# One transformer layer with expert lookup: two of three prompt tiles go through output, memory attention and queries beside the expert stream

## The edit

Group `front` shrinks to tile 0. A new group `mid` holds tiles 1 and 2; its pieces are put at the head of each `background()`, at pairs 0 to 45, and everything that was in the background stands behind it, at later pairs (`SAMPLE_AT = 46`). The buffer of 8,192 words that the weights of a background group go through is treated as two halves, each reloaded as soon as its last reader is done; `mid`, `back` and the sample's last part (`tail`) use them in turn. Tile 3's attention units are now one pair apart instead of two. The final norms of tiles 0 and 1 move two and three heads later.

```diff
-FINAL_SQUARES = {PAIR_AT[n, 1]: t for t, n in enumerate((17, 18, 26))}
-FINAL_NORMS = {PAIR_AT[n, 5]: t for t, n in enumerate((17, 18, 26))}
-SAMPLE_HEADS_AT = 27
+FINAL_SQUARES = {PAIR_AT[n, 1]: t for t, n in enumerate((19, 21, 26))}
+FINAL_NORMS = {PAIR_AT[n, 5]: t for t, n in enumerate((19, 21, 26))}
+SAMPLE_HEADS_AT = 28
...
-KEYS_AT, VALUES_AT, KIND_DONE = (14, 54), (41, 67), (51, 73)
-STATE_AT = 75
-OUT_AT = {PT - 1: 91, PT: 95}
-QUERIES_AT = 106
-UNITS_AT = 113
-MEM_OUT_AT = {PT - 1: 126, PT: 189}
-EXPERT_AT = {PT - 1: 134, PT: 196}
-MEM_KEYS_AT = (150, 162)
-MEM_VALUES_AT = (176, 184)
+SCORES_FROM = {ROUTED[1, 0] - 1: 47, ROUTED[3, 0] - 1: 175, ROUTED[SAMPLE, 0] - 1: 223}
+SAMPLE_AT = 46
+PAGES_AT = 51
+KEYS_AT, VALUES_AT, KIND_DONE = (61, 97), (83, 110), (93, 116)
+STATE_AT = 117
+BACK_OUT = 131
+MEM_KEYS_AT = 173
+MEM_VALUES_AT = MEM_KEYS_AT + 22
+SAMPLE_ROWS = MEM_VALUES_AT + 10
...
+        front = Group(1, (0,), 4)
+        mid = Group(2, (1, 2), 2, (0, 1))
+        back = Group(3, (3, SAMPLE), 2, (1, 0))
+        tail = Group(4, (3, SAMPLE), 2, (0, 1))
+        front_wq = base.part(RING_AT, KC * D).take(KC, D)
+        front_w_mq = base.part(RING_AT, KC * 512).take(KC, 512)
...
+        LOADS = [["mid out", "mid mq", "mid wq", "back out", "back mo", "back wq", "keys", "values", "last wq"],
+                 ["front mo", "mid out", "mid mo", "mid wq", "back out", "back mq", "back wq", "keys", "values",
+                  "last mo", "last wq"]]
+
+        def load_in(r, name):
+            return bank_in[r], 16 * (LOADS[r].index(name) + 1)
...
+            halves = [slice(0, 512), slice(512, 1024)]
             sp.wait_ge(out_done, 2 * len(front.tiles))
-            sp.dma_start(front.w_mq, w_mq).then_inc(mq_in, 16)
-            sp.dma_start(front.wq[:, 4:8, :], wq[:, 4:8, :]).then_inc(wq_in, 16)
+            sp.dma_start(front_w_mq, w_mq).then_inc(w_out_in, 16)
+            sp.dma_start(front_wq[:, 4:8, :], wq[:, 4:8, :]).then_inc(wq_in, 16)
             sp.wait_ge(mkv_done, 4)
-            sp.dma_start(w_mo, w_mo_rows).then_inc(mo_in, 16)
+            load_half(1, w_mo_rows)
             for n in range(4):
                 sp.wait_ge(mkv_ready, n + 1)
                 buf, name, t = (mk, "p_mem_k", n) if n < 2 else (mv, "p_mem_v", n - 2)
                 sp.dma_start(out[name][0, 0, t * P:(t + 1) * P].rearrange("m h d -> m (h d)"),
                              buf[:, t, :]).then_inc(y_stored, 16)
             sp.wait_ge(qm_done, HM)
-            sp.dma_start(front.wq[:, 0:4, :], wq[:, 0:4, :]).then_inc(wq_in, 16)
-            sp.wait_ge(qp_done, H)
+            sp.dma_start(front_wq[:, 0:4, :], wq[:, 0:4, :]).then_inc(wq_in, 16)
+            load_half(mid.home[0], w_out[:, :, halves[0]])
+            sp.wait_ge(mo_done, 2)
+            load_half(mid.home[1], w_out[:, :, halves[1]])
+            sp.wait_ge(out_done, 4)
+            load_half(mid.home[0], w_mq)
+            sp.wait_ge(out_done, 6)
+            load_half(mid.home[1], w_mo_rows)
+            sp.wait_ge(qm_done, 2 * HM)
+            load_half(mid.home[0], wq[:, :, halves[0]])
+            sp.wait_ge(mo_done, 6)
+            load_half(mid.home[1], wq[:, :, halves[1]])
+            sp.wait_ge(ps_done, 4 * 3)
...
+            def output_piece(grp, t, half, part):
                 R = rows_of(t)
-                pe.wait_ge(w_out_in, 16 * (KC if nth == 1 else KC + 1))
-                pe.wait_ge(catT_ready, 2 * t + 2)
-                for half in range(2):
-                    n = 2 * t + half
-                    b = grp.out_bank(n)
-                    bank = claim(b)
-                    for k in range(KC):
-                        if k == KC // 2:
-                            yield
-                        ins = pe.matmul(bank[0:R, :], grp.catT[t][:, k, 0:R],
-                                        grp.w_out[k][:, half * 512:(half + 1) * 512],
-                                        start=(k == 0), stop=(k == KC - 1))
+                n = grp.out_index(t, half)
+                b = grp.out_bank(n)
+                if part == 0:
+                    pe.wait_ge(*grp.out_in[half])
+                    pe.wait_ge(catT_ready, 2 * t + 2)
+                    claim(b)
+                for k in range(part * KC // 2, (part + 1) * KC // 2):
+                    ins = pe.matmul(banks[b][0:R, :], grp.catT[t][:, k, 0:R], grp.w_out(k, half),
+                                    start=(k == 0), stop=(k == KC - 1))
+                if part == 1:
                     ins.then_inc(out_done, 1)
                     freed[b] = (out_added, n + 1)
...
+            cat_transposes(0)
+            for half in range(2):
+                for part in range(2):
+                    output_piece(front, 0, half, part)
...
-            memory_values(front, units - 1)
-            pe.wait_ge(m_oT_ready, units)
-            for t in front.tiles:
-                for half in range(2):
-                    memory_output(front, 1, t, half)
-            for t in front.tiles:
-                transpose_rows(hn3[:, t, :], P)
+            memory_values(front, HM - 1)
+            pe.wait_ge(m_oT_ready, HM)
+            for half in range(2):
+                memory_output(front, 0, half)
...
+            for four in range(2):
+                key_scores_of(front, 0, four)
+            for t in mid.tiles:
+                cat_transposes(t)
+            def output_steps(grp, at):
+                order = [(t, half, part) for half in range(2) for t in grp.tiles for part in range(2)]
+                for i, (t, half, part) in enumerate(order):
+                    yield max(at + i, 0)
+                    if grp is back and i == 1:
+                        cat_transposes(SAMPLE)
+                    output_piece(grp, t, half, part)
+                for i, t in enumerate(grp.tiles):
+                    yield at + 9 + 2 * i
+                    transpose_rows(grp.hn[t][0:rows_of(t)], rows_of(t))
+                for hh in range(HM):
+                    yield at + 12 + hh
+                    memory_query(grp, hh)
+            def unit_steps(grp, at, tiles):
+                units = [HM * t + hh for t in tiles for hh in range(HM)]
+                for i in range(len(units) + 4):
+                    yield at + i
+                    if i == 0:
+                        pe.wait_ge(qm_ready, grp.nth * HM)
+                    if i < len(units):
+                        mem_scores(grp, units[i])
+                    if 0 <= i - 3 < len(units):
+                        memory_probsT(grp, units[i - 3])
+                    if 0 <= i - 4:
+                        memory_values(grp, units[i - 4])
+            def row_steps(grp, at, tiles):
+                for i, t in enumerate(tiles):
+                    for half in range(2):
+                        yield at + 2 * i + half
+                        if half == 0:
+                            pe.wait_ge(m_oT_ready, HM * min(t + 1, PT) + (t == SAMPLE))
+                        memory_output(grp, t, half)
+                for i, t in enumerate(tiles[:-1]):
+                    yield at + 2 * i + 5
+                    transpose_rows(grp.hn[t], P)
+                yield at + 2 * len(tiles) + 3
+                transpose_rows(grp.hn[tiles[-1]][0:rows_of(tiles[-1])], rows_of(tiles[-1]))
+            def expert_steps(grp, at, tiles):
+                cols = slice(grp.at[tiles[0]], grp.at[tiles[-1]] + rows_of(tiles[-1]))
+                for hh in range(H):
+                    yield at + hh
+                    expert_query(grp, hh, cols)
+                for i, t in enumerate(tiles):
+                    yield at + H + 1 + i
+                    pe.wait_ge(qp_ready, grp.nth * H)
+                    for four in range(2):
+                        key_scores_of(grp, t, four)
             def background():
-                yield 2
+                yield from output_steps(mid, -2)
+                yield from unit_steps(mid, 15, mid.tiles)
+                yield from row_steps(mid, 27, mid.tiles)
+                yield from expert_steps(mid, 35, mid.tiles)
+                yield SAMPLE_AT + 2
...
+                yield from output_steps(back, BACK_OUT)
+                yield from unit_steps(back, BACK_OUT + 17, (3,))
+                yield from row_steps(back, BACK_OUT + 25, (3,))
+                yield from expert_steps(back, BACK_OUT + 31, (3,))
...
-                    act.wait_ge(scores_stored, 16 * max(len(front.tiles), t + 1))
+                    act.wait_ge(scores_stored, 16 * {1: 3}.get(t, t + 1))
...
+            rows_transposed(mid, mid.tiles)
             head_exp(0)
             for p, (n, x) in enumerate(PAIRS):
-                if x == 0 and n < HEADS:
-                    load_scores(ROUTED_BEFORE[n] + 2)
+                if x in (0, 7) and n < HEADS:
+                    load_scores(min([ROUTED_BEFORE[n] + 2] + [i - 1 for i, at in SCORES_FROM.items() if p < at]))
...
```

(177 more changed lines are left out.)

378 lines of the change are left out of this document (149 added, 229 removed).

## The computation

```python
def trunk_layer(h, pos, s0, nsa_fn, mk, mv, lw):
    ...
    h = h + mixer_output(o_ret, rg, gn_g, o_cmp, o_slc, o_win, gates, w_out).astype(h.dtype)
    h = h + mem_attend(rms_norm(h, g_mem), mk, mv, w_mq, w_mo).astype(h.dtype)
    h = h + peer_ffn(rms_norm(h, g_ffn), p_wq, p_keys, p_u, p_v).astype(h.dtype)
    return h, s_new, nsa_state

def mem_attend(hn, mk, mv, w_mq, w_mo):          # 4 heads of 128, 256 memory rows
    q = (hn @ w_mq).reshape(B, L, H_MEM, HD_MEM)
    s = jnp.einsum('blhd,bmhd->bhlm', q, mk).astype(jnp.float32) * (HD_MEM ** -0.5)
    p = jax.nn.softmax(s, axis=-1).astype(mv.dtype)
    o = jnp.einsum('bhlm,bmhd->blhd', p, mv).reshape(B, L, H_MEM * HD_MEM)
    return o @ w_mo

def chunk(xc):                                   # peer_ffn: 8 heads, 16 experts each
    q = (xc @ wq).reshape(PEER_CHUNK, PEER_HEADS, 2, PEER_DKEY // 2)
    s = jnp.einsum('chpd,hpkd->chpk', q, subkeys).astype(jnp.float32)
    ...                                          # top 16 of 16 x 16 candidates
    act = jax.nn.gelu(jnp.einsum('cd,chkd->chk', xc, u[expert]).astype(jnp.float32))
    return jnp.einsum('chk,chkd->cd', (g * act).astype(v.dtype), v[expert])
```

## Where the time went without the edit

| | |
|---|---|
| median of 3 runs | 2205.47 us |
| span of the profiled execution | 2208.5 us |
| busy: TensorE, VectorE, ScalarE, GpSimd | 70%, 60%, 18%, 29% |
| end of the mixer's last gated rows, start of tile 0's output transposes | 430.1 us |
| last expert query product of tiles 0 to 2 ends | 640.3 us |
| first gather of expert rows, last gather | 653.1 us, 2181.0 us |
| bytes moved by DMA | 661.03 MB, of it 562.07 MB on the gathers' queue |
| DMA by fortieths of the span, slices 1 to 12 (to 663 us) | 7 2 2 3 3 3 0 2 4 2 0 3 tenths |
| slices 13 to 40 | 9 in all but one (8) and the last (6) |

### Profiler output for the unedited kernel

One profiled execution on the slowest core, in us unless ns is written; L12 is line 12 of the kernel. 1 busy time (PEld: TensorE's weight loads), 2 busy tenths in 40 slices (PEclk: granted clock), 3 DMA queues, 4 the chain that ended last, 5 costly groups with the idle time before them and its releaser, 6 DMA issues. The chain is left out here.

```text
span 2208.5 us, 23977 instructions
## 1 busy us (share of the span) xinstructions
PE 1544.1 (70%) x8223; PEld 650.3 (29%) x8223; DVE 1325.1 (60%) x4056; ACT 397.7 (18%) x1228; POOL 634.7 (29%) x560
## 2 busy tenths in 40 slices
PE   6999988898875674747555956757665777455554
PEld 3444755545441231212111222223111333111111
DVE  2312067511228776767697767877777677587755
ACT  3011345413320121002001111112111011100001
POOL 0000000000016536433333334433333334244442
PEclk9999779999886896668666978778888667777787
DMA  7223330242039998999989999999999999999996
GB/s 233 76 76 102 93 143 1 76 136 95 0 111 408 399 406 361 400 399 349 328 344 385 389 407 388 404 396 414 418 416 411 390 373 397 416 378 390 393 395 276
DMA packets 128864, 661.03 MB, mean 299 GB/s; under 512 B 25296, under 2 KB 36592, under 8 KB 60800
## 3 DMA queue, kind: packets, MB, share of 16 engines
q0 software_dynamic: 78016, 562.07, 63.7%
q1 hardware_dynamic: 45736, 89.17, 11.6%
q10 hardware_dynamic: 4992, 8.26, 1.1%
HBM read 649.08 MB, written 14.56 MB: 300 GB/s over the span
## 5 line engine op out<-in xcount | busy, mean ns | idle before, releaser
L1451 PE MATMUL row_sum<-arena 64*64 64x512 f32 x4096 | 731.7, 847 | 565.3 <-DVE arena L2461 544.2
L802 POOL DMA_INDIRECT arena<-in_peer_uv,expert x512 | 581.5, 1136 | 1277.3 <-PE row_sum L1451 756.0
L2425 DVE CUSTOM_DVE_ANT_0 arena<-arena 128x1024 f32<-128x1024 f32 x520 | 637.9, 1227 | 386.0 <-DMA arena<-in_peer_uv,expert 376.5
L1451 PEld LDWEIGHTS row_sum<-arena 64*64 64x64 f32 x4096 | 171.0, 173 | 1011.7 <-DVE arena L2461 730.5
L1662 ACT ACTIVATE arena<-arena 128x2 f32<-128x2 f32 x260 | 53.2, 205 | 1181.0 <-DVE arena L2425 1175.2
L853 PE MATMUL bank<-arena 128*128 128x512 f32 (+2 forms) x288 | 99.4, 572 | 0.0
L853 PE MATMUL row_sum<-arena 128*128 128x512 f32 (+3 forms) x272 | 96.5, 559 | 0.0
L2444 DVE TENSOR_TENSOR arena<-arena 128x128 f32<-128x128 f32 x256 | 75.0, 293 | 8.0
L2461 DVE SCALAR_TENSOR_TENSOR arena<-arena 128x128 f32<-128x128 f32 x256 | 73.8, 288 | 0.1
L1665 ACT ACTIVATE arena<-arena 128x2 f32<-128x2 f32 x260 | 53.3, 205 | 107.9 <-DVE arena L2431 107.8
L776 POOL DMA_INDIRECT arena<-in_cache_cmp_k,blk_idx x2 | 2.0, 1002 | 201.1 <-PE bank L853 201.1
(11 more groups left out here) (325 smaller groups left out, 1889.4 us busy)
## 6 DMA issues: line engine op xcount, KB each, us to landing
arena<-in_w_in SPq DMA_DIRECT2D x6, 2048.0 KB, 7.7
arena<-in_peer_uv,expert POOLq DMA_INDIRECT x512, 9.5
arena<-in_peer_wq SPq DMA_DIRECT2D x2, 4096.0 KB, 33.2
arena<-in_w_mo SPq DMA_DIRECT2D x3, 2048.0 KB, 20.2
arena<-in_w_out SPq DMA_DIRECT2D x8, 512.0 KB, 13.6
arena<-in_w_mq SPq DMA_DIRECT2D x2, 2048.0 KB, 19.3
arena<-in_peer_wq SPq DMA_DIRECT2D x2, 2048.0 KB, 11.2
sc_scores<-arena ACTq DMA_DIRECT2D x4, 1024.0 KB
```

Of the source, the lines that this page charges most:

```text
L802: pool.indirect_dma_start(out=ring[k], out_offset=None, in_=a["peer_uv"], in_offset=bass.IndirectOffsetOnAxis(ap=idx, axis=0)).then_inc(ro ...
L1451: ins = pe.matmul(row_sum[r][o * HALF:(o + 1) * HALF, cols], spread[tokens, p % SPREADS, y, :], ring[k][tokens, D + half * 512:D + (half + ...
L2425: return dve.tensor_tensor_reduce(out=ring[k][:, 0:D], in0=ring[k][:, 0:D], in1=other, scale=1.0, scalar=0.0, op0=ALU.mult, op1=ALU.add, a ...
```

## Timing with the edit

The edit saved 4.5% of the run time.

The changed kernel takes 2102.49 us (median of 4 runs, 2099.8 to 2102.96) against 2202.53 us for the kernel before in the same comparison: ratio 0.9553, 95% interval 0.9521 to 0.9585. The forecast was 2115 us, 2092 to 2150.

What follows compares the result with a forecast made beforehand. TensorE bounds the kernel ahead of the expert stream, where only tile 0's chain counts, and DMA bounds it from there. 2205 - 119 (earlier first fetch) + 21 (weight reloads) + 8 (blocking pieces) = 2115 us, range 2092 to 2150.

Steps and rivals of the forecast that it cites:

- only tile 0's chain counts ahead of the stream: Before the expert stream: the first head needs tile 0 alone, so the first fetch should come near 534 us, not 653.1.
- DMA bounds the stream: From the first expert fetch on: DMA share 0.98 to 1.01, with VectorE busy 75 to 77% and TensorE 65 to 78%.
- The sum for that chain, 119 us: Ahead of the stream: work of 122 us leaves the path, less 3 us as tile 0's norm is no longer hidden.
- The query products at 128 columns: Ahead of the stream: memory queries 21 to about 4 us, saving 17; expert queries 4 x 10.5 to about 8, saving 33.
- the norm of tile 0: Ahead of the stream: it no longer hides behind other tiles' products, which gives 3 us back.
- the eight attention units: Ahead of the stream: 3.44 us each in steady state, less in the first ones; about 22 us leave the path.
- the output products of tiles 1 and 2: Ahead of the stream: 13.97 us of products each, starts 15.6 us apart; 31 us leave the path.
- The 8.4 MB of weights read again, 21 us: In the stream: memory query, memory output and expert query weights reloaded at its 389 to 409 GB/s add 21 us.
- 8 us allowed for pieces that block a pair: In the stream: an allowance of 8 us for pieces of added work that block a pair or come late.
- the products at 85 us: In the stream: TensorE gets some 85 us of products over 46 pairs of 5.9 us; most should fit.
- the growth of the stream: In the stream: 21 us for weights read once more plus 8 us for pieces that block or come late.
- The feared side: First 46 pairs: in-order TensorE pieces stall expert products, 8.2 us instead of 5.9, costing 106 us, total 2213; slower 0.03.

## Review

### Why the prediction was right, and where its terms were off

- **Main cause.** The time fell from 2202.5 to 2102.5 us because the first expert gather starts 114.3 us earlier (538.8 instead of 653.1 us) while the DMA-bound stream behind it grew by far less: by 6.3 us between the two profiled executions (1555.4 to 1561.7 us), and by about 14 us against the medians, as the profiled execution of the kernel before was some 8 us slower than its median. With the same work of tiles 1 and 2 issued all at pair 0 (a pair is two gathers of 1 MB) instead of beside 46 pairs, the first gather was as early (539.4 us), but GpSimd then waited 119.2 us for a ring buffer and the kernel took 2194.5 us. So 92 of the 100 us are the overlap itself.
- **The claim that only tile 0's chain counts ahead of the stream, and that DMA bounds the stream:** right. The forecast of the first gather was 534 us, measured 538.8 us. The DMA share over the stream's two parts is 1.00 and 0.99. The forecast read it as 0.98 to 1.01 for the kernel before too, but from pair 46 to 91 it was only 0.94 there, which left room that the change also used (below).
- **The sum for that chain, 119 us, measured 111.5 us,** and 2.8 us more came from the mixer, which the sum did not hold. Two terms were mis-sized. The query products at 128 columns were put at about 4 us (memory) and 8 us (expert), a fifth of their time at 384 columns, without a row for it. They take 7.4 us and 16.4 us. A product of this float32 kernel is two matmul instructions, and 32 instructions at 128 columns last 3.74 us, where at 384 columns they last 10.5 us, which is a little more than a third; the saving was thus 13.5 and 25.2 us, not 17 and 33. The other term is the norm of tile 0. Its idle time was sized well: TensorE stands idle for 5.1 us instead of 2.2, the 3 us of the forecast. But the slow rows behind the gap were not in the sum: the eight transposes took 1.97 us where eight others took 1.04 to 1.09, and the first 32 expert query products 5.65 us where the next 32 took 3.74. TensorE's granted clock was 0.99 up to the end of the 5 us of idle time, 0.50 (its level of 1.2 GHz) in the 2.8 us behind them, 0.65 in the next 5.5 us and 1.00 (2.4 GHz) after that. The Trainium skill says in "TensorE: Matmul & The Clock Gate", "What's actually happening", that the array clock stands at half until activity releases it; the trace agrees, with the transposes at 0.50 taking twice the time of the same eight at full clock. On the other side the eight attention units saved 25 us instead of 22, and the output products of tiles 1 and 2 did save 31 us.
- **The 8.4 MB of weights read again, 21 us:** this term was too large. It divided the bytes by the stream's mean rate, as if every added byte displaced a gathered one. With these loads left out the 46 pairs beside tiles 1 and 2 took 249.9 us instead of 258.2, and the kernel 2099.0 us instead of 2102.5; the kernel's few runs leave room for anything from nothing to about 15 us. The engines moved 385 GB/s without the reloads and 403 with them, so more than half of the loads went into capacity that the gathers did not use. How much there is depends on the stretch: nearly bare ones at the end of the stream ran at 393 GB/s in the kernel before and at 398 in a variant of it. The Trainium skill, "DMA: Bandwidth & Descriptors", "Queues, rings and completion order", has each DMA engine take turns between the queues it has work for; in these pairs the gathers moved 94.83 MB on a software queue and the weights 8.39 MB on a hardware queue. No run here shows whether that is the mechanism.
- **8 us allowed for pieces that block a pair:** not needed as far as it was tested. With three quarters of the output and query products of tiles 1 and 2 (and half of their memory output) left out the kernel took 2105.3 us, no less, and the stretch 258.8 us. The forecast put the products at 85 us; TensorE's busy time in these pairs is 66 us above that of bare pairs, at a higher clock (0.88 against 0.76). It is 80% busy there, but once the expert sums run its pieces are at most 3.7 us long in a pair of 5.6 us.
- **Not in the forecast:** the change also gathers the sample's value pages one a pair and loads windows and state earlier. Put alone into the kernel before, this took it from 2204.9 to 2194.4 us. The changed kernel has this gain as well: the 69 pairs with most of the sample's work take 418.1 us instead of 434.6, at a DMA share of 0.99 instead of 0.96. It does not show in the 213 pairs without tiles 1 and 2 as a whole (1271.9 us before, 1271.3 us after), which move 5.1 MB more than before; that is about 13 us at their rate, an estimate. So part of the small growth of the stream is owed to this rearrangement, and not to cheap overlap; a kernel with the overlap alone was not run.
- **The sum as measured:** -114.3 us for the first gather and +3.2 us for the 46 pairs with tiles 1 and 2 against 46 bare ones (258.2 and 255.0 us), -0.6 us for the other 213, and 3.7 us around the last gathers make the 108 us between the profiled executions; the medians differ by 100.0 us. The 3.2 us are too low a price: the loaded pairs begin the stream with an empty ring, and 3.8 MB fewer of the gathers' bytes landed in them than in the bare ones, about 10 us at 393 GB/s (an estimate) that falls to later pairs. The forecast of 2115 us was 12.5 us too high: the growth of the stream was put at 29 us and was about 14, the earlier start was put at 119 us and was 114.3, and the kernel before took 3 us less than the 2205 us it started from. The first two errors have opposite signs, so they cancel in part.
- **The feared side:** pairs of 8.2 us beside tiles 1 and 2 would have undone the gain. They take 5.6 us.

### What to carry to other kernels

When a long stage is bound by DMA and a stage ahead of it by TensorE, ask what the first transfer of the long stage really needs; everything else of the early stage can ride beside the stream. Here moving two tiles of it won 114 us ahead of the stream and lengthened the stream by about 14 us against the medians. Price the added work by leaving it out of the same stretch of the same kernel: two stretches at different places differ in how full the ring is when they begin, and dividing the added bytes by the mean rate gave 21 us where the stretch showed 8.3. Compare a profiled execution with the median of its kernel before reading a difference of a few us from it. And when products get narrower, take their duration at the new width from a row: a third of the columns took a little more than a third of the time, not a fifth, and the idle gap that other tiles used to fill appears in the chain, with a slower clock behind it.

### What was not expected of the hardware

DMA share and DMA rate are different things: a stretch of gathers of 8 KB rows stood at a share of 0.98 and 385 GB/s, and the same stretch with 8.4 MB of contiguous weight loads at 1.00 and 403 GB/s. A much busier TensorE did not slow the stream: its busy time in 46 pairs was 207 us in the changed kernel and 164 us with most of the products of tiles 1 and 2 left out, at equal length (258.2 and 258.8 us). Its granted clock was 0.76 of full speed in bare pairs, 0.88 in these, and 0.80 with most of those products left out.
